# Router products of a Hymba/MoE encoder layer: router weights stationary in four column quarters, one matmul that adds and turns them

## The chip, the cores and the metric

The kernel runs on one core of one Trainium2 chip. The time is device time in microseconds (us) of one execution. The hardware profiler gives one profiled execution, to which all rows below belong.

## The reference

One layer of a bidirectional encoder on 16 meta tokens and 2048 tokens of width 1024. The change lies between the output projection and the choice of experts:

```python
h = h + jnp.concatenate([attn, conv], axis=-1) @ w_out[l]
# moe(rms_norm(h, norm2_g[l]), ...):
logits = t.astype(jnp.float32) @ router_w.astype(jnp.float32) + router_b.astype(jnp.float32)
top_val, top_idx = lax.top_k(logits, TOP_K)          # 4 of 32 experts
gates = jax.nn.softmax(top_val, axis=-1)
# every token then goes through its 4 experts (clamped SwiGLU, D_FF = 1024), summed with the gates
```

All inputs are float32. The router product is (2048 x 1024) @ (1024 x 32).

## The kernel before

The program has five stages, one after the other: `project` (input projection), `attend` (attention and the convolution), `route` (layer norm of the convolution, output projection, residual, norm, router, top 4, places in the slot list), `plan` (a table of passes) and `experts`. Each stage is a block in which TensorE (PE), VectorE (DVE), ScalarE (ACT), GpSimd (POOL) and SyncE (SP) run their own streams, and semaphores alone tie them together.

The change is in `route`. It handles 16 tiles of 128 tokens in a software pipeline written out by hand: each engine has a list of (lag, task), and in its iteration i runs each task of the list, in the list's order, for tile i - lag. PE's list is at line 1308: `project_left` (lag 6), `ranks` (8), `turn` (7), `biases` (8), `variance` (2), `mean` (0), `project_right` (6), `router` (7). So mean exists up to iteration 15, variance up to 17, the projection up to 21, turn and router in iterations 7 to 22.

- `project_left` and `project_right` (L1231 to L1233): 24 float32r matmuls each, one half of the columns of `h @ w_out`, into `op_ps`. The left half of the next tile waits until DVE's `residual` (L1333) has read all of `op_ps`: `wait(pe, h2_ready, t)`.
- `turn` (L1253): eight 128x128 transposes of the normed rows `hn` into `tp_ps`. ACT's `copy_turned` (L1175) copies them to `hnT`, in ACT's iteration t + 8. In ACT's list it stands behind `copy_gates` (L1185) and `root_conv` (L1201), and ahead of `split_high` (L1160).
- `root_conv` waits for the variance of its tile and also for a mean two tiles on: in ACT's iteration t + 8 that is the mean of tile t + 7, which PE makes in its iteration t + 7, the one that holds turn(t).
- `router` (L1265): eight float32 matmuls with a 128x128 block of `hnT` as the stationary operand and 32 columns of router weights `rw` moving. Each appears in the trace as two weight loads and two matmuls. DVE's `pick_top` (L1348) takes the logits.
- `biases` (L1287) is the gated sum of the output biases, `mean` (L1295) and `variance` (L1304) belong to the layer norm of the convolution.
- At the start of `route`, w_out is loaded by SP in eight blocks kk (in two DMAs each for kk below 4), one semaphore for each block. ACT (L1218) and DVE (L1435, L1438) and POOL (L1130) split the blocks in high and low parts, by the steps `[[], [0], [1, 2], [3, 4], [5, 6], [7]]`.

Of the kernel before, what the change touches and what calls it, by code (L numbers as in the profile page):

```python
# [23 lines left out]
ALU = mybir.AluOpType  # L24
ACT = mybir.ActivationFunctionType
# [3 lines left out]
P = 128  # L29
# [903 lines left out]
def route(k):  # L933
# [4 lines left out]
    with ExitStack() as ctx:  # L938
        def sb(name, shape, dt=F32):
            return ctx.enter_context(nc.sbuf_tensor("route_" + name, shape, dt))  # L940
# [36 lines left out]
        logits = sb("logits", [P, EXPERTS])  # L977
        best = two("best", [P, 8])
# [24 lines left out]
        w_loaded = [sem(f"w_loaded{kk}") for kk in range(KD)]  # L1003
# [31 lines left out]
        hnT_ready = sem("hnT_ready")  # L1035
        router_ready = sem("router_ready")
# [14 lines left out]
        root_ready = sem("root_ready")  # L1051
        chain0, chain1, chain2 = sem("vec_chain_norm"), sem("vec_chain_pick"), sem("vec_chain_place")
# [4 lines left out]
        W_STEPS = [[], [0], [1, 2], [3, 4], [5, 6], [7]]  # L1057

        b_low = slice(2 * EXPERTS, 3 * EXPERTS)
        b_raw = x_t[0]  # L1060
        w_raw = h2 + hn + h2b + [hnT[:, :, :].rearrange("p k t -> p (k t)"), x_t[1]]
# [14 lines left out]
        with nc.Block() as block:  # L1076
# [69 lines left out]
            def _(act):  # L1146
# [29 lines left out]

                def exponentials(t, par, m):
                    act.wait_ge(best_ready, t + 1)
                    nc.scalar.activation(powers[par][:, :], best[par][:, 0:TOP], ACT.Exp, bias=neg_best[:, 0:1],
                                         accum_out=power_sum[par][:, :]).then_inc(powers_ready, 1)  # L1180
# [33 lines left out]
                def weight_high(t, par, m):  # L1214
                    for kk in weights_at(t):
                        if kk % 2 == 0:
                            act.wait_ge(w_loaded[kk], 32 if kk < GROUP else 16)
                            nc.scalar.activation(w_high[:, kk, :], w_raw[kk][:, :], ACT.Copy).then_inc(w_high_ready, 1)  # L1218

                pipeline(act, TILES, [(9, copy_gates), (3, root_conv), (8, copy_turned), (6, split_high), (7, square),  # L1220
# [3 lines left out]
            def _(pe):  # L1224
# [23 lines left out]
                def turn(t, par, m):  # L1248
                    pe.wait_ge(hn_ready, t + 1)

                    wait(pe, hnT_ready, t)
                    for kk in range(KD):
                        mm = nc.tensor.transpose(tp_ps[:, kk, :], hn[par][:, kk * P:(kk + 1) * P], k.ident[:, :])  # L1253
                    mm.then_inc(hn_turned, 1)

                def router(t, par, m):
                    if isinstance(t, int) and t == 0:
                        pe.wait_ge(small_loaded, 48)
                    pe.wait_ge(hnT_ready, t + 1)

                    wait(pe, logits_taken, t)
                    wait(pe, gateT_ready, t)
                    wait(pe, rank_taken, t)
                    for kk in range(KD):
                        mm = nc.tensor.matmul(lg_ps[:, 0:EXPERTS], hnT[:, kk, :], rw[:, kk, :],  # L1265
                                              start=kk == 0, stop=kk == KD - 1)
                    mm.then_inc(router_ready, 1)
# [30 lines left out]
                def variance(t, par, m):  # L1298
# [4 lines left out]
                    for c in range(CC):  # L1303
# [4 lines left out]
                unrolled(pe, TILES, [(6, project_left), (8, ranks), (7, turn), (8, biases), (2, variance), (0, mean),  # L1308
                                     (6, project_right), (7, router)])

            @block.vector
            def _(dve):
# [5 lines left out]
                nc.vector.tensor_copy(token[:, :], token_i[:, :])  # L1318
                setup.after(nc.vector.memset(k.count[:, :], 0.0))
# [111 lines left out]
                def weight_parts(t, par, m):  # L1431
                    for kk in weights_at(t):
                        if kk % 2 == 1:
                            dve.wait_ge(w_loaded[kk], 32 if kk < GROUP else 16)
# [605 lines left out]
```

## Time and profile before

| what | us |
|---|---|
| median of 3 runs | 3571.49 (3569.51 to 3578.12) |
| the profiled execution | 3573.76 |
| its span, first to last instruction | 3572.2 |
| of this, `route` with `plan`'s first waits | about 713 to 1045 |
| `experts` | about 1045 to 3572 |
| PE busy over the span | 3444.2 (96%) |
| DVE busy | 2285.4 (64%) |
| ACT busy | 1628.6 (46%) |

Busy time is that of an engine's own instructions; start times are microseconds from the span's start. PE's matmuls are pipelined, so the time between two starts, and not one's duration, is what a stream of them costs.

### The profile page before, as it was taken

To read this page: it belongs to the slowest core of one execution; us is meant where nothing else is said; L and a number is where in the kernel's file an instruction comes from. 1 tells how busy PE (TensorE), PEld (TensorE's weight loads), DVE (VectorE), ACT (ScalarE), POOL (GpSimd) and SP (SyncE) were. 2 spreads that over 40 slices of the span, in tenths; PEclk is the share of its full clock that TensorE was granted. 3 is DMA by queue.
4 is the path that set the end of the run, shared out by engine and by line. 5 is a ranking of instruction groups with operands and counts; after the bars stand their busy time and mean duration, and the time that the engine had idled before them with its cause. 6 is when DMAs were issued, how large, how long until landed. Compare 5 with 4: busy or idle time off the path is not lost.

```text
span 3572.2 us, 61467 instructions
## 1 busy us (share of the span) xinstructions
PE 3444.2 (96%) x22018; PEld 3063.9 (86%) x22018; DVE 2285.4 (64%) x3068; ACT 1628.6 (46%) x2336; POOL 859.0 (24%) x817
## 2 busy tenths in 40 slices
PE   8999989979949999999999999999999999999998
PEld 6777766668838999999999999899999999999997
DVE  2389988657755555555556666566666676676775
ACT  2222269856623333343444444444444454454454
POOL 0000034324422222222222232212222322322222
PEclk9999989989969999999999999999999999999999
DMA  3000000032224555555556666566667667667666
GB/s 114 24 18 24 1 25 0 1 101 101 96 87 152 165 165 160 166 169 170 172 180 184 187 192 194 176 212 211 212 199 236 215 214 237 215 214 233 216 217 192
DMA packets 385384, 539.82 MB, mean 151 GB/s; under 512 B 22386, under 2 KB 288627, under 8 KB 385236
## 3 DMA queue, kind: packets, MB, share of 16 engines
q1 hardware_dynamic: 356516, 454.56, 38.6%
q0 software_dynamic: 25712, 82.50, 10.0%
q10 hardware_dynamic: 3040, 1.14, 0.2%
q8 instruction: 82, 1.34, 0.2%
q14 instruction: 34, 0.28, 0.0%
HBM read 478.74 MB, written 59.38 MB: 151 GB/s over the span
## 4 chain that ended last, share of the span: by engine, by line
PE 69%; DMA 0%; issue 0%; DVE 0%; ACT 0%; POOLq 0%; POOL 0%; ACTq 0%
PE experts_gu_ps L1887 15%; PE experts_gu_ps L1886 15%; PE experts_gu_ps L1888 15%; PE experts_dn_ps L1902 8%; PE experts_dn_ps L1900 8%; PE experts_dn_ps L1901 8%; PE experts_xt_ps L1865 2%; DMA experts_xs<-hn_rows,experts_index 0%; DMA experts_index<-slot_list 0%; DVE experts_wl L1934 0%; ACT experts_wh L1801 0%; POOL experts_xs L1738 0%; POOLq L1594 0%; POOLq L1602 0%; DVE experts_xl L1942 0%
## 5 line engine op out<-in xcount | busy, mean ns | idle before, releaser
L1886 PE MATMUL experts_gu_ps<-experts_xh,experts_wh 128*128 128x256 f32 (+12 forms) x4096 | 1185.7, 289 | 4.6 <-issue 3.0
L1887 PE MATMUL experts_gu_ps<-experts_xl,experts_wh 128*128 128x256 f32 (+12 forms) x4096 | 1186.3, 290 | 0.0
L1888 PE MATMUL experts_gu_ps<-experts_xh,experts_wl 128*128 128x256 f32 (+12 forms) x4096 | 1185.5, 289 | 0.0
L1934 DVE TENSOR_TENSOR experts_wl<-experts_raw,experts_wh 128x2048 fp32r<-128x2048 f32 x388 | 1012.1, 2616 | 193.4 <-ACT experts_wh L1801 193.4
L1886 PEld LDWEIGHTS experts_gu_ps<-experts_xh,experts_wh 128*128 128x128 f32 x4096 | 779.9, 190 | 6.6 <-issue 5.4
L1887 PEld LDWEIGHTS experts_gu_ps<-experts_xl,experts_wh 128*128 128x128 f32 x4096 | 780.2, 190 | 1.2
L1888 PEld LDWEIGHTS experts_gu_ps<-experts_xh,experts_wl 128*128 128x128 f32 x4096 | 779.8, 190 | 0.0
L1801 ACT ACTIVATE experts_wh<-experts_raw 128x2048 fp32r<-128x2048 f32 x388 | 740.3, 1908 | 9.7 <-DMA experts_raw<-in_w_gate_up 9.5
L1968 DVE TENSOR_SCALAR experts_g_act<-experts_gu_ps,bias_gu 128x256 f32<-128x256 f32 (+1 forms) x256 | 137.9, 539 | 633.0 <-PE experts_gu_ps L1888 633.0
L1830 ACT ACTIVATE experts_sg<-experts_g_act 128x256 f32<-128x256 f32 (+1 forms) x256 | 118.3, 462 | 860.0 <-DVE experts_g_act L1968 860.0
L1900 PE MATMUL experts_dn_ps<-experts_wh,experts_ah 128*128 128x512 f32 x1232 | 491.4, 399 | 0.0
L1902 PE MATMUL experts_dn_ps<-experts_wh,experts_al 128*128 128x512 f32 x1232 | 481.8, 391 | 0.0
L1901 PE MATMUL experts_dn_ps<-experts_wl,experts_ah 128*128 128x512 f32 x1232 | 480.2, 390 | 0.0
L1751 POOL TENSOR_TENSOR experts_sg<-experts_g_act,experts_sg 128x256 f32<-128x256 f32 (+1 forms) x256 | 245.6, 959 | 905.9 <-ACT experts_sg L1830 779.6
L198 DVE SCALAR_TENSOR_TENSOR conv<-hc,taps,conv (+2 forms) x480 | 334.4, 762 | 6.0 <-issue 1.6
L1776 POOL DMA_INDIRECT out<-experts_y_rows,experts_kept x77 | 122.2, 1586 | 818.0 <-ACT experts_y_rows L1847 799.2
L1847 ACT ACTIVATE experts_y_rows<-experts_dn_ps,experts_kept 128x512 f32<-128x512 f32 x154 | 106.0, 689 | 388.1 <-PE experts_dn_ps L1902 388.1
L1902 PEld LDWEIGHTS experts_dn_ps<-experts_wh,experts_al 128*128 128x128 f32 x1232 | 231.2, 188 | 50.0
L1901 PEld LDWEIGHTS experts_dn_ps<-experts_wl,experts_ah 128*128 128x128 f32 x1232 | 231.8, 188 | 45.5
L1900 PEld LDWEIGHTS experts_dn_ps<-experts_wh,experts_ah 128*128 128x128 f32 x1232 | 231.6, 188 | 44.3
L448 PE MATMUL project_u_ps<-project_xT,project_w_in 128*128 128x256 f32 (+1 forms) x1152 | 252.0, 375 | 0.0
L448 PEld LDWEIGHTS project_u_ps<-project_xT,project_w_in 128*128 128x128 f32 x1152 | 217.1, 202 | 31.6 <-issue 6.7
(248 smaller groups left out, 3820.4 us busy)
## 6 DMA issues: line engine op xcount, KB each, us to landing
experts_raw<-in_w_gate_up SPq DMA_DIRECT2D x520, 512.0 KB, 4.4
experts_raw<-in_w_down SPq DMA_DIRECT2D x256, 512.0 KB, 4.7
project_x_rows<-in_x SPq DMA_DIRECT2D x16, 512.0 KB, 3.6
route_x_t<-in_x SPq DMA_DIRECT2D x16, 512.0 KB, 4.1
hn_rows<-route_hn SPq DMA_DIRECT2D x16, 512.0 KB, 2.9
out<-route_h2b SPq DMA_DIRECT2D x16, 512.0 KB, 2.6
project_w_in<-in_w_in SPq DMA_DIRECT2D x8, 896.0 KB, 8.8
hn_rows<-attend_zeros SPq DMA_DIRECT2D x3, 512.0 KB
```

The source lines that it names most:

```text
L198: return k.nc.vector.scalar_tensor_tensor(out=k.conv[:, c, ds(first, width)], in0=k.hc[:, c, ds(first + (1 + t), width)], scalar=k.taps[:, ...
L448: return nc.tensor.matmul(u_ps[:, c, half, 0:cols], w_in[:, kk, first:first + P], xT[par][:, kk, 0:cols], start=kk == 0, stop=kk == KD - 1)
L1751: pool.tensor_tensor(sg[f % 2][:, 0:width], g_act[f % 2][:, 0:width], sg[f % 2][:, 0:width], ALU.mult).then_inc(gs_ready, 1)
L1801: nc.scalar.activation(wh[c % 3][:, part * 4:part * 4 + 4, :], raw[of][:, :, :], ACT.Copy) \
L1886: nc.tensor.matmul(o, h[:, kk, at], xh[:, kk, 0:width], start=kk == 0, stop=False)
L1887: nc.tensor.matmul(o, h[:, kk, at], xl[:, kk, 0:width], start=False, stop=False)
L1888: mm = nc.tensor.matmul(o, lo[:, kk, at], xh[:, kk, 0:width], start=False, stop=kk == KD - 1)
L1900: nc.tensor.matmul(o, ah[:, f, at], h[:, f, :], start=f == 0, stop=False)
L1901: nc.tensor.matmul(o, ah[:, f, at], lo[:, f, :], start=False, stop=False)
L1902: mm = nc.tensor.matmul(o, al[:, f, at], h[:, f, :], start=False, stop=f == F - 1)
L1934: nc.vector.tensor_tensor(wl[c % 3][:, ks, :], raw[(2 * c + part) % 3][:, :, :], wh[c % 3][:, ks, :].bitcast(F32), ALU.subtract) \
L1968: nc.vector.tensor_scalar(g_act[f % 2][:, 0:width], gu_ps[:, f % 2, 0, 0:width], bias_gu[:, f, ds(e, 1)], LIMIT, ALU.add, ALU.min) \
```

## The change

The router product is made in two steps. `router_quarters` multiplies with the router weights stationary (32 columns) and the turned rows moving (128 columns): the eight blocks kk go to four column quarters of the array, and so to four groups of 32 rows of `tp_ps[:, 0, :]`, two blocks added in each. ACT copies the result to SBUF (`quarters`, which is `hnT[:, 0, :]`). One more matmul with `quarters` stationary and four stacked identities (`fold`) moving adds the four quarters and turns the result to tokens x experts. On PE `router_quarters` stands between `mean` and `project_right`, `router` stays behind `project_right`. The blocks of w_out share semaphores by step, so each block waits for all DMAs of its step.

```diff
+        fold = sb("fold", [P, EXPERTS])
...
-        w_loaded = [sem(f"w_loaded{kk}") for kk in range(KD)]
+        W_STEPS = [[], [0], [1, 2], [3, 4], [5, 6], [7]]
+        w_loaded = {}
+        for step in W_STEPS[1:]:
+            w_loaded.update(dict.fromkeys(step, sem(f"w_loaded{step[0]}")))
+        w_parts = {kk: 16 * sum(N_KV if other < GROUP else 1 for step in W_STEPS if kk in step for other in step)
+                   for kk in range(KD)}
...
+        quarters = hnT[:, 0, :]
...
+                def copy_quarters(t, par, m):
+                    act.wait_ge(quarters_ready, t + 1)
+                    nc.scalar.activation(quarters, tp_ps[:, 0, :], ACT.Copy).then_inc(quarters_copied, 1)
+
...
-                            act.wait_ge(w_loaded[kk], 32 if kk < GROUP else 16)
+                            act.wait_ge(w_loaded[kk], w_parts[kk])
...
-                pipeline(act, TILES, [(9, copy_gates), (3, root_conv), (8, copy_turned), (6, split_high), (7, square),
+                pipeline(act, TILES, [(9, copy_gates), (3, root_conv), (8, copy_turned), (8, copy_quarters), (6, split_high), (7, square),
...
                     wait(pe, hnT_ready, t)
+                    wait(pe, quarters_copied, t)
...
-                def router(t, par, m):
+                def router_quarters(t, par, m):
                     if isinstance(t, int) and t == 0:
                         pe.wait_ge(small_loaded, 48)
                     pe.wait_ge(hnT_ready, t + 1)
+                    for n in range(2):
+                        for j in range(4):
+                            kk = n * 4 + j
+                            mm = nc.tensor.matmul(tp_ps[j * EXPERTS:(j + 1) * EXPERTS, 0, :], rw[:, kk, :],
+                                                  hnT[:, kk, :], start=n == 0, stop=n == 1,
+                                                  tile_position=(0, j * EXPERTS))
+                    mm.then_inc(quarters_ready, 1)
+
+                def router(t, par, m):
+                    pe.wait_ge(quarters_copied, t + 1)
 
                     wait(pe, logits_taken, t)
                     wait(pe, gateT_ready, t)
                     wait(pe, rank_taken, t)
-                    for kk in range(KD):
-                        mm = nc.tensor.matmul(lg_ps[:, 0:EXPERTS], hnT[:, kk, :], rw[:, kk, :],
-                                              start=kk == 0, stop=kk == KD - 1)
-                    mm.then_inc(router_ready, 1)
+                    if isinstance(t, int) and t == 0:
+                        pe.wait_ge(folded, 1)
+                    nc.tensor.matmul(lg_ps[:, 0:EXPERTS], quarters, fold[:, :], start=True, stop=True) \
+                      .then_inc(router_ready, 1)
...
                 unrolled(pe, TILES, [(6, project_left), (8, ranks), (7, turn), (8, biases), (2, variance), (0, mean),
+                                     (7, router_quarters),
                                      (6, project_right), (7, router)])
...
+                nc.vector.tensor_reduce(fold[:, :], k.ident[:, :].rearrange("p (j e) -> p e j", e=EXPERTS), AX_X, ALU.add) \
+                  .then_inc(folded, 1)
```

On PE, iteration 8 between the turn and the projection's right half, before (`tp_ps` takes the turned rows, `mv_ps` mean and variance, `op_ps` the projection):

```order
L1277 MATMUL route_lg_ps<-ident,route_gate_parts 96x128
L1253 MATMUL route_tp_ps<-ident,route_hn 128x128 x8
L1287 MATMUL route_gb_ps<-route_b_parts,route_gateT 128x512 x2
L1304 MATMUL route_mv_ps<-route_side,route_ones 128x128 x4
L1295 MATMUL route_mv_ps<-conv,route_ones 128x128 x4
L1231 MATMUL route_op_ps<-w_high,route_mixed_high 128x512
```

and now:

```order
L1301 MATMUL route_lg_ps<-ident,route_gate_parts 96x128
L1267 MATMUL route_tp_ps<-ident,route_hn 128x128 x8
L1311 MATMUL route_gb_ps<-route_b_parts,route_gateT 128x512 x2
L1328 MATMUL route_mv_ps<-route_side,route_ones 128x128 x4
L1319 MATMUL route_mv_ps<-conv,route_ones 128x128 x4
L1277 MATMUL route_tp_ps<-route_hnT,route_rw 32x128 x8
L1244 MATMUL route_op_ps<-w_high,route_mixed_high 128x512
```

The eight products with `hnT` stand ahead of the right half of the projection. On PE at that half's end, before (L1265 is the router, `lg_ps` its logits):

```order
L1232 MATMUL route_op_ps<-w_low,route_mixed_high 128x512
L1233 MATMUL route_op_ps<-w_high,route_mixed_low 128x512
L1265 MATMUL route_lg_ps<-route_rw,route_hnT 128x32 x8
L1231 MATMUL route_op_ps<-w_high,route_mixed_high 128x512
L1232 MATMUL route_op_ps<-w_low,route_mixed_high 128x512
```

and now:

```order
L1245 MATMUL route_op_ps<-w_low,route_mixed_high 128x512
L1246 MATMUL route_op_ps<-w_high,route_mixed_low 128x512
L1290 MATMUL route_lg_ps<-route_fold,route_hnT 128x32
L1244 MATMUL route_op_ps<-w_high,route_mixed_high 128x512
L1245 MATMUL route_op_ps<-w_low,route_mixed_high 128x512
```

One matmul stands between the right half of one tile and the left half of the next, where eight stood. On ACT in the same iteration, now (L1214 is `root_conv`, L1184 `copy_turned`, L1188 `copy_quarters`, L1169 `split_high`):

```order
L1198 ACTIVATE route_gateT<-route_lg_ps 96x128
L1214 ACT_TABLE_LOAD
L1214 ACTIVATE route_deviation<-route_mv_ps,eps 128x128
L1184 ACTIVATE route_hnT<-route_tp_ps 128x1024
L1188 ACTIVATE route_hnT<-route_tp_ps 128x128
L1169 ACTIVATE route_mixed_high<-qT 128x512
```

The copy of the turned rows keeps its place behind `root_conv`, and the copy of the quarters is put right behind it.

## Rows read from the trace of the kernel before

**Rows 1.** Busy time of each engine in stretches of `route`: PE, PEld, DVE, ACT, POOL, PEclk, DMA.

```profile
760.00:905.00 145.00, 143.59 (x819) 124.59 (x818) 101.45 (x267) 88.56 (x153) 44.42 (x56) 1.00 0.24 85
```

**Rows 2.** Timeline of PE, iteration 8: start, us, line, count.

```profile
793.35 1.06 PE L1295 MATMUL route_mv_ps<-conv,route_ones 128*128 128x128 f32 x8
794.17 0.48 PE L1231 MATMUL route_op_ps<-w_high,route_mixed_high 128*128 128x512 f32 x1
...
799.53 0.39 PE L1233 MATMUL route_op_ps<-w_high,route_mixed_low 128*128 128x512 f32 x1
799.76 1.86 PE L1265 MATMUL route_lg_ps<-route_rw,route_hnT 128*128 128x32 f32 x16
801.46 0.48 PE L1231 MATMUL route_op_ps<-w_high,route_mixed_high 128*128 128x512 f32 x1
```

**Rows 3.** Timeline of ACT in the same stretch.

```profile
794.48 1.28 ACT L1201 ACT_TABLE_LOAD   x1 [2.85 <-issue]
795.78 0.37 ACT L1201 ACTIVATE route_deviation<-route_mv_ps,eps 128x128 f32<-128x128 f32 x1
796.04 1.02 ACT L1175 ACTIVATE route_hnT<-route_tp_ps 128x1024 f32<-128x1024 f32 x1
```

**Rows 4.** Timeline of DVE at the end of the projection's right half.

```profile
799.96 1.23 DVE L1333 TENSOR_TENSOR route_h<-route_op_ps,route_x_t 128x1024 f32<-128x1024 f32 x1 [1.05 <-PE route_op_ps L1233]
```

**Rows 5.** Timeline of PE, iteration 6, where no router stands between two projections.

```profile
767.77 0.40 PE L1233 MATMUL route_op_ps<-w_high,route_mixed_low 128*128 128x512 f32 x1
769.58 0.47 PE L1231 MATMUL route_op_ps<-w_high,route_mixed_high 128*128 128x512 f32 x1 [1.41 <-DVE route_h L1333]
```

**Rows 6.** Timeline of PE in `attend`: float32 products in two column halves, then transposes.

```profile
702.41 0.88 PE L833 MATMUL attend_o_ps<-attend_pT,attend_v_band 128*64 128x128 f32 x12 [0.89 <-ACT attend_pT L861]
703.09 0.42 PE L833 MATMUL attend_o_ps<-attend_pT,attend_v_meta_rows 128*64 128x128 f32 x4
703.43 1.09 PE L816 MATMUL attend_pt_ps<-ident,attend_probs 128*128 128x128 f32 x8
```

**Rows 7.** Timelines of PE and ACT, iteration 16 (variance but no mean).

```profile
924.74 0.48 PE L1231 MATMUL route_op_ps<-w_high,route_mixed_high 128*128 128x512 f32 x1
...
925.29 1.02 ACT L1175 ACTIVATE route_hnT<-route_tp_ps 128x1024 f32<-128x1024 f32 x1
```

**Rows 8.** Timelines of PE and ACT, iteration 18 (neither variance nor mean).

```profile
954.74 1.03 ACT L1175 ACTIVATE route_hnT<-route_tp_ps 128x1024 f32<-128x1024 f32 x1 [0.60 <-PE route_tp_ps L1253]
...
955.00 0.40 PE L1231 MATMUL route_op_ps<-w_high,route_mixed_high 128*128 128x512 f32 x1
```

**Rows 9.** Timelines of ACT, PE and DVE, last tile (iteration 22).

```profile
1016.98 1.02 ACT L1175 ACTIVATE route_hnT<-route_tp_ps 128x1024 f32<-128x1024 f32 x1 [1.44 <-PE route_tp_ps L1253]
...
1018.06 3.62 PE L1265 MATMUL route_lg_ps<-route_rw,route_hnT 128*128 128x32 f32 x16 [0.26 <-ACT route_hnT L1175]
...
1021.72 0.19 DVE L1348 TENSOR_TENSOR route_logits<-route_lg_ps,route_rb 128x32 f32<-128x32 f32 x1 [2.60 <-PE route_lg_ps L1265]
```

**Rows 10.** Busy time by stretch, around one idle time of PE in `experts`.

```profile
2271.55:2274.59 3.04, 0.01 (x1) 0.01 (x1) 0.00 (x0) 0.69 (x1) 1.52 (x1) 1.00 0.51 100
...
2275.95:2279.36 3.41, 3.41 (x18) 3.41 (x17) 0.00 (x0) 0.00 (x0) 0.00 (x0) 0.50 0.69 129
```

**Rows 11.** Timeline of PE, iteration 6: the projection at the lower clock.

```profile
755.33 0.63 PE L1232 MATMUL route_op_ps<-w_low,route_mixed_high 128*128 128x512 f32 x1
755.75 0.63 PE L1233 MATMUL route_op_ps<-w_high,route_mixed_low 128*128 128x512 f32 x1
```

**Rows 12.** Timelines of DVE and ACT at the start of `route`.

```profile
715.43 0.69 DVE L1418 SCALAR_TENSOR_TENSOR conv<-route_mv_ps,conv 128x512 f32<-128x512 f32 x1 [1.38 <-PE route_mv_ps L1295]
...
722.75 0.70 DVE L1435 CAST w_high<-route_h 128x1024 fp32r<-128x1024 f32 x1 [1.42 <-DMA route_h<-in_w_out]
...
727.65 1.06 ACT L1218 ACTIVATE w_high<-route_hn 128x1024 fp32r<-128x1024 f32 x1 [5.65 <-DMA route_hn<-in_w_out]
...
728.74 1.23 DVE L1438 TENSOR_TENSOR w_low<-route_hn,w_high 128x1024 fp32r<-128x1024 f32 x1 [5.29 <-ACT w_high L1218]
```

More of the change, by code:

```diff
@@ L1035, in route @@
         hnT_ready = sem("hnT_ready")
+        quarters_ready = sem("quarters_ready")
+        quarters_copied = sem("quarters_copied")
         router_ready = sem("router_ready")
@@ L1051, in route @@
         root_ready = sem("root_ready")
+        folded = sem("folded")
         chain0, chain1, chain2 = sem("vec_chain_norm"), sem("vec_chain_pick"), sem("vec_chain_place")
@@ L1056, in route @@
         w_conv = a["w_out"][0, ATTN:].rearrange("(c p) n -> c p n", p=P)
-        W_STEPS = [[], [0], [1, 2], [3, 4], [5, 6], [7]]
         b_low = slice(2 * EXPERTS, 3 * EXPERTS)
         b_raw = x_t[0]
+        quarters = hnT[:, 0, :]
         w_raw = h2 + hn + h2b + [hnT[:, :, :].rearrange("p k t -> p (k t)"), x_t[1]]
@@ L1433, in weight_parts @@
                         if kk % 2 == 1:
-                            dve.wait_ge(w_loaded[kk], 32 if kk < GROUP else 16)
+                            dve.wait_ge(w_loaded[kk], w_parts[kk])
                             nc.vector.tensor_copy(w_high[:, kk, :], w_raw[kk][:, :]).then_inc(w_high_odd, 1)
```

## The prediction

> **What bounds it now.** I read the stretches first. In `route`, while all of the pipeline runs, PE is busy 143.59 of 145.00 us at the full clock, DVE 101.45 and ACT 88.56 [rows 1]: PE's own order sets the time, and every gap put into it is paid. Then PE's timeline over one iteration [rows 2]: the right half of the projection starts at 794.17, its last matmul at 799.53, the router's 16 passes run from 799.76 to 801.46 (1.70 us, 106 ns each), and the next tile's left half starts at once. Then the engines it talks to: ACT, which copies the turned rows [rows 3], and DVE, which must have read `op_ps` before the next left half [rows 4].
>
> **1. The router's old place: gives 0.12 us a tile, not 1.5.** The router was a filler. DVE starts the residual when the right half is done, at 799.96, and is through at 801.19 [rows 4]; PE needs that before the next left half. With the router in between, the step from the last matmul of the right half to the next left half is 801.46 - 799.53 = 1.93 us [rows 2]. Without any router it is 769.58 - 767.77 = 1.81 us, with PE waiting for DVE [rows 5]. The one matmul that now stands there (two passes of 0.11 us) fits into that wait. So of 1.70 us, 0.12 us comes back per tile; 14 tiles (iterations 7 to 20) give 1.7 us.
>
> **2. The new wait for `hnT`: the main term.** `router_quarters` needs the copy of the turned rows before `project_right`; until now PE had the 5.6 us of that half as cover for it. In iterations 7 to 15 the copy cannot be earlier: on ACT it is behind `root_conv`, which waits for the mean that PE makes right ahead of the quarters. Rows: the mean's last pass ends about 794.41 (793.35 + 1.06 [rows 2]); ACT loads its table at 794.48, takes the root at 795.78, and copies from 796.04 to 797.06 [rows 3]. From the copy's start to PE's next start is 1018.06 - 1016.98 = 1.08 us where PE did wait for it [rows 9]. So PE goes on at 796.04 + 1.08 = 797.12 and not at 794.17: 2.95 us in each of nine iterations, 26.5 us. ACT cannot get ahead to shrink it, since the wait is for the same iteration's mean. In iterations 16 and 17 only the variance holds ACT: 925.29 + 1.08 - 924.74 = 1.63 us [rows 7], twice, 3.3 us. In 18 to 21 the turn itself does: 954.74 + 1.08 - 955.00 = 0.82 us [rows 8], four times, 3.3 us. Together 33.1 us.
>
> **3. The quarters themselves: 16 passes.** Old and new form have no row in common, so I bound them. Without overlap of the quarters a pass costs what it does now, 0.106 us: 1.70 us, with a change of tile shape 1.85. Perfect overlap of four would be a quarter of that, 0.43 us. The nearest row is a float32 product with 128 moving columns in two column halves: 12 passes from 702.41 to 703.09, 57 ns each [rows 6]. Its last 4 take until 703.43, 85 ns each, so the way back to the full array costs about 0.1 us. The two passes of a matmul stand one behind the other in the same quarter, so I expect neighbours to overlap in pairs and not four at once: 16 x 0.057 + 0.1 = 1.0 us. The Trainium skill, TensorEngine Tiling (Array Packing), section Theoretical Speedup, promises up to 4x for a dimension of at most 32; by that, as an estimate, this term would be about 0.5 us and the sum 7.5 us lower. The same page, section Tiling Modes, Key Properties, says that a change of mode drains the array, which speaks against a short burst like this one; the slower last passes of the row in `attend` agree. In iterations 7 to 21 the term is 15 x 1.0 = 15.0 us (bounds 6.8 and 27.8).
>
> **4. The last tile.** It already waits for the copy and runs at the lower clock: 16 passes and their end take 1018.06 to 1021.72 until DVE has the logits [rows 9]. Now: twice the 1.0 us, an end of 0.3, a copy of 128x128 on ACT (0.37 at most, the root of the same shape [rows 3]), two slow passes and their end 0.4: 3.1 against 3.66. A gain of 0.6 us (bounds: 1.8 gained, 1.1 lost).
>
> **5. The clock.** An idle time of 1.41 us leaves the clock full ([rows 5]; the matmul behind it takes 0.47 us, as at the full clock [rows 2]). One of 3.04 us in the middle of a full stream, ended at 2274.59, was followed at 2275.95 by 3.41 us at 0.50, which is 1.2 instead of 2.4 GHz [rows 10]. The new idle time, 797.12 - 794.41 = 2.7 us, is nearer to the second. At the lower clock the projection's matmuls start 0.42 us apart [rows 11], against 0.23 [rows 2]: such a fall costs 3.41 x (1 - 0.23/0.42) = 1.55 us. I take seven falls in the nine iterations with the long stall: 10.9 us (bounds none and nine, 0 and 14.0).
>
> **6. Edits at nothing.** The group waits for w_out: only block 1 had a start that hung on its own DMA, 722.75; it now waits for block 2 as well, which ACT took at 727.65. DVE's next step was waiting for ACT's part of block 2 until 728.74 anyway [rows 12], and the cast of 0.70 us ends before that. POOL's low part of block 1 starts 5 us later, but its next one, of block 3, still waits for a cast that DVE makes only after its step on block 2. The sum for `fold` on DVE is one reduction in the 1.38 us in which it waits for PE [rows 12]. ACT's small copy and `split_high` behind it are about 1.5 us later after the turned copy, under the 5.6 us of `project_right`; ACT has 56 us of 145 free [rows 1].
>
> **The sum.** -1.7 + 33.1 + 15.0 - 0.6 + 10.9 = +56.7 us. The profiled execution took 3573.76 us, 2.27 above the median of 3571.49; the difference is put on the median: **3628 us**, +1.6%. With the low ends of terms 3 to 5 it is +36 us (3607); with the high ends +75 us (3646).
>
> **Rivals.**
> - *The clock stays full.* The idle time is shorter than the 3.04 us one, and work is dense around it. Everything else as above: +45.8 us, 3617. Chance 0.22. The rows on both sides of 2.7 us leave it open.
> - *The quarters do not overlap.* The two passes of a matmul may keep each quarter to itself, or a drain may follow each: term 3 becomes 27.8 and term 4 is a loss of 1.1; +71 us, 3643. Against it: two halves do overlap [rows 6]. Chance 0.12.
> - *The stall is much shorter*, because the copy is ready nearer to the mean's end than I read (ACT's table load slipping ahead of the wait, say): 1.28 us less in eleven iterations, and no fall of the clock, +32 us, 3603. Against it: in each full iteration the load starts after the mean [rows 3]. Chance 0.04.
> - *Faster.* The copy is in time and the next left half does not hang on DVE: then per tile 1.70 goes, 0.22 and a well-packed 0.43 come, and 16 x 1.05 = 17 us are gained, 3555. It decides where PE's two waits, for `hnT` and for the residual, are under 1.05 us together. That is what the Trainium skill's recipe of swapping stationary and moving operand with column tiling (TensorEngine Tiling (Array Packing), section Performance Considerations) would give for 32 columns. Against it: rows 3 and rows 5 each show one of the two waits. Chance 0.03.
> - *The change does not do what it says*: the tile position is not taken, or the profile shows full arrays. The time would be that of no overlap, 3643; its chance is in that case's. *No net change*, by a cover for the stall that I have not seen: 0.03.
>
> **How the numbers follow.** The forecast has 0.56, the other slower cases 0.38. Any slower case is over +30 us, and 0.3% of the time, about what a measurement of this kernel can tell from no change, is 11 us: slower 0.94, same 0.03, faster 0.03. The range goes from the low ends (3603, where the short stall also lies) to 3647.
>
> **What would show it.** In an iteration from 7 to 15 PE idles 2.7 us ahead of the products with `hnT`, released by ACT's copy; the 16 passes take about 1 us; PE idles about 1.3 us ahead of the next left half, released by DVE's residual; the iteration grows from 16.4 to 20 us or more; half-clock stretches appear in most of the nine; iterations 18 to 20 grow by 1.7 us. `experts` keeps its length. I am wrong if the copy is done when PE comes to it, or if the passes take 1.7 us.

## The result, and the profile of the changed kernel

| | before | changed |
|---|---|---|
| median, us | 3570.89 (3569.51 to 3578.12, 4 runs) | 3620.43 (3618.55 to 3622.41, 4 runs) |
| profiled execution, us | 3573.76 | 3618.55 |
| its span, us | 3572.2 | 3616.0 |
| first projection matmul (L1231, now L1244) starts at | 753.48 | 753.59 |
| last start of a bias product (L1287, now L1311) | 1027.45 | 1073.12 |
| between these two | 273.97 | 319.53 |
| first gate and up product of `experts` (L1886, now L1913) | 1084.62 | 1130.30 |

The changed kernel is slower: ratio 1.0135, 95% interval 1.0119 to 1.0151. The two profiled executions differ by 44.8 us. Between the first projection matmul and the last bias product of `route` the difference is 45.6; the first of the two starts 0.1 us later than before, and from the second to the end of the span the kernel is 1.9 us shorter, of which about 1.5, by the estimate of the prediction's term 5, is the fall of the clock in `experts` [rows 10], which its trace does not have. The stages ahead and behind keep their length otherwise.

What PE waits for in that stretch (the waits of PE, 760 to 1050 us, changed kernel; us in total, times, longest):

```profile
PE route_tp_ps L1277 <- ACT route_hnT L1184: 28.2, 15, 2.8
PE route_op_ps L1244 <- DVE route_h L1360: 19.8, 15, 1.4
PE route_lg_ps L1297 <- DVE route_gate_parts L1405: 1.2, 3, 0.4
```

Before, PE had waited 1.4 us for the residual, once. Now ACT's copy of the turned rows costs 28.2 us. The second row is not a cost of its own: it is the time that the old router product had filled.

PE's timeline in iterations 8 and 9 of the changed kernel, to be read against [rows 2]:

```profile
801.97 0.64 PE L1277 MATMUL route_tp_ps<-route_hnT,route_rw 128*32 128x128 f32 x16 [2.70 <-ACT route_hnT L1184]
802.55 0.50 PE L1244 MATMUL route_op_ps<-w_high,route_mixed_high 128*128 128x512 f32 x1
...
807.93 0.39 PE L1246 MATMUL route_op_ps<-w_high,route_mixed_low 128*128 128x512 f32 x1
808.16 0.30 PE L1290 MATMUL route_lg_ps<-route_fold,route_hnT 128*128 128x32 f32 x2
809.74 0.47 PE L1244 MATMUL route_op_ps<-w_high,route_mixed_high 128*128 128x512 f32 x1 [1.27 <-DVE route_h L1360]
...
818.04 1.06 PE L1319 MATMUL route_mv_ps<-conv,route_ones 128*128 128x128 f32 x8
821.79 1.08 PE L1277 MATMUL route_tp_ps<-route_hnT,route_rw 128*32 128x128 f32 x16 [2.70 <-ACT route_hnT L1184]
822.81 0.80 PE L1244 MATMUL route_op_ps<-w_high,route_mixed_high 128*128 128x512 f32 x1
...
829.17 0.39 PE L1246 MATMUL route_op_ps<-w_high,route_mixed_low 128*128 128x512 f32 x1
```

Iteration 8: 2.70 us idle ahead of the quarters, 0.58 us for their 16 passes, 5.38 us for the right half, and 1.81 us from its last matmul to the next left half. Iteration 9 has the same idle time, but the quarters take 1.02 us and the right half 6.36: the clock fell at 821.53. ACT in iteration 9 is in the order of [rows 3], each step behind the mean:

```profile
819.17 1.28 ACT L1214 ACT_TABLE_LOAD   x1 [2.72 <-issue]
820.46 0.37 ACT L1214 ACTIVATE route_deviation<-route_mv_ps,eps 128x128 f32<-128x128 f32 x1
820.73 1.01 ACT L1184 ACTIVATE route_hnT<-route_tp_ps 128x1024 f32<-128x1024 f32 x1
```

In iteration 12 it is not; the load of the table starts when the variance is ready, 0.7 us ahead of the mean's end at 881.58:

```profile
880.84 1.28 ACT L1214 ACT_TABLE_LOAD   x1 [1.92 <-PE route_mv_ps L1328]
```

The clock, from the busy time by stretch (behind the length and the busy times of five engines stands the granted clock, here 0.50) for three of the five falls:

```profile
821.53:824.94 3.41, 3.15 (x21) 2.35 (x22) 1.17 (x2) 1.52 (x4) 1.92 (x2) 0.50 0.31 113
862.49:865.90 3.41, 2.97 (x21) 2.17 (x22) 0.85 (x2) 1.73 (x4) 1.91 (x2) 0.50 0.41 155
903.45:906.86 3.41, 3.33 (x22) 2.44 (x23) 1.23 (x2) 1.36 (x4) 1.76 (x2) 0.50 0.38 138
```

They come in iterations 7, 9, 11, 13 and 15, where PE's idle time is 2.70 to 2.79 us: four begin 0.1 to 0.4 us before that idle time ends, the fifth 0.14 us after it. The same idle time in iterations 8 and 10 came with none, nor did one of 1.89 us in 12 and 14.

### The profile page after: what moved, and what is told of

Same layout as the page of the kernel before. It is cut to its first block, busy times and chain, and to the rows that moved or that the text cites. A ratio compares the mean times of both kernels' runs of the same rounds, so it can differ in the third digit from the quotient of the medians.

```text
span 3616.0 us, 61549 instructions
## 1 busy us (share of the span) xinstructions
PE 3439.7 (95%) x22050; PEld 3048.8 (84%) x22050; DVE 2287.9 (63%) x3069; ACT 1632.8 (45%) x2352; POOL 852.9 (24%) x817
## 4 chain that ended last, share of the span: by engine, by line
PE 68%; DMA 0%; issue 0%; DVE 0%; ACTq 0%; ACT 0%; POOLq 0%
PE experts_gu_ps L1915 14%; PE experts_gu_ps L1914 14%; PE experts_gu_ps L1913 14%; PE experts_dn_ps L1929 8%; PE experts_dn_ps L1927 8%; PE experts_dn_ps L1928 8%; PE experts_xt_ps L1892 2%; DMA experts_index<-slot_list 0%; DMA experts_xs<-hn_rows,experts_index 0%; DVE experts_wl L1961 0%; ACTq L1716 0%; DVE experts_xl L1969 0%; ACT experts_xh L1834 0%; POOLq L1629 0%; POOLq L1759 0%
## 5 line engine op out<-in xcount | busy, mean ns | idle before, releaser
L1913 PE MATMUL experts_gu_ps<-experts_xh,experts_wh 128*128 128x256 f32 (+12 forms) x4096 | 1185.2, 289 | 3.5 <-issue 1.9
L1913 PEld LDWEIGHTS experts_gu_ps<-experts_xh,experts_wh 128*128 128x128 f32 x4096 | 779.2, 190 | 5.5 <-issue 4.3
L448 PEld LDWEIGHTS project_u_ps<-project_xT,project_w_in 128*128 128x128 f32 x1152 | 217.2, 202 | 31.6 <-issue 6.7
```

Of the source, the lines that this page charges most:

```text
L448: return nc.tensor.matmul(u_ps[:, c, half, 0:cols], w_in[:, kk, first:first + P], xT[par][:, kk, 0:cols], start=kk == 0, stop=kk == KD - 1)
L1913: nc.tensor.matmul(o, h[:, kk, at], xh[:, kk, 0:width], start=kk == 0, stop=False)
```

## The experiments

"Stretch" below is from the first projection matmul to the last bias product in the profile. At both of its ends the granted clock is 0.50 for a time that differs between the profiles: from the first projection matmul on it is so for 3.0 us (e9) to 6.0 us (e4), and the last tile runs at 0.50 in some and partly at 1.00 in others. That moves a stretch by one or two us for reasons that have nothing to do with the edit. Each kernel's ratio is to runs of the kernel before on the same chip.

| kernel | median us | ratio, 95% interval | stretch us |
|---|---|---|---|
| before | 3570.5 to 3571.8 | | 273.97 |
| changed | 3620.43 | 1.0135 (1.0119 to 1.0151) | 319.53 |
| e1, copy ahead | 3583.96 | 1.0034 (1.0021 to 1.0047) | 285.96 |
| e2, filler | 3610.68 | 1.0109 (1.0093 to 1.0124) | 312.76 |
| e3, half router | 3692.44, not comparable | | 271.92 |
| e4, quarters behind | 3570.20 | 0.9997 (0.9988 to 1.0007) | 272.21 |
| e5, waits and fold | 3572.97 | 1.0004 (0.9994 to 1.0013) | 274.78 |
| e6, split residual | 3567.58 | 0.9988 (0.9979 to 0.9997) | 269.62 |
| e7, e1 and e6 | 3572.76 | 1.0005 (0.9996 to 1.0014) | 273.47 |
| e9, loop order | 3623.21 | 1.0147 (1.0132 to 1.0163) | 322.94 |
| e10, all | 3559.97 | 0.9966 (0.9954 to 0.9978) | 261.77 |
| e11, frame of e10, old router | 3568.20 | 0.9992 (0.9983 to 1.0001) | 270.02 |

**e1: the copy of the turned rows ahead of root_conv.**

```diff
-                pipeline(act, TILES, [(9, copy_gates), (3, root_conv), (8, copy_turned), (8, copy_quarters), (6, split_high), (7, square),
+                pipeline(act, TILES, [(9, copy_gates), (8, copy_turned), (3, root_conv), (8, copy_quarters), (6, split_high), (7, square),
```

> The changed kernel with one move: on ACT copy_turned stands ahead of root_conv. Theory (the wait for hnT behind root_conv and the mean is the main term): in iterations 7 to 17 the copy ends about 793.2 against a need at 794.2 in the old timeline, so the 2.7 and 1.37 us idle times of PE ahead of the quarters vanish (28 us) and with them all five falls of the clock (7.4 us); 0.8 us stay in iterations 18 to 21. Time 3620 - 36 = 3584 us. Rival (the quarters themselves, by changes of tile shape, are the cost): under 5 us gained, 3615 or more. Second rival: root_conv now comes 1 us later and DVE's centre and scaling hold back mean or variance; then a new idle time of PE ahead of L1328, 3595 or more.

Measured 3583.96 us. PE's waits in e1, 760 to 1010 us, and its timeline around the quarters of iteration 8:

```profile
PE route_op_ps L1244 <- DVE route_h L1360: 19.8, 15, 1.4
PE route_tp_ps L1277 <- ACT route_hnT L1184: 1.9, 3, 0.6
```

```profile
795.13 1.06 PE L1319 MATMUL route_mv_ps<-conv,route_ones 128*128 128x128 f32 x8
796.12 0.65 PE L1277 MATMUL route_tp_ps<-route_hnT,route_rw 128*32 128x128 f32 x16
796.69 0.51 PE L1244 MATMUL route_op_ps<-w_high,route_mixed_high 128*128 128x512 f32 x1
```

The wait is gone, the clock stays at 1.00 from 758 us to the end of the projections, and one move on another engine gives back 36.5 of 49.5 us. What is left is the quarters, and an idle time of 0.6 us ahead of them in iterations 18 to 21: the iterations 8 to 10 of e1 take 17.06 to 17.08 us where the kernel before took 16.42. The mean's eight passes end in a step of 0.99 us and not 0.82, so the entry into the quarters costs 0.17 us where no wait hides it. Neither rival holds.

**e2: the idle time filled, the wait left.** Eight matmuls whose result the projection overwrites, tiles 0 to 8:

```diff
+                def filler(t, par, m):
+                    for n in range(8 if t < 9 else 0):
+                        nc.tensor.matmul(op_ps[:, 512:1024], mixed_high[1 - par][:, 0, :], w_high[:, 0, 512:1024],
+                                         start=True, stop=True)
...
-                                     (7, router_quarters),
+                                     (7, filler), (7, router_quarters),
```

> The changed kernel with eight extra 128x512 float32r matmuls in iterations 7 to 15, between mean and the wait for hnT; they write the half of op_ps that the projection's right half then starts anew, so they only fill the idle time. 8 x 0.229 = 1.83 us of the 2.7 us. Theory (the falls come from the long idle time, and cost 7.4 us in the five iterations that have one): no fall at 0.50 between 757 us and the end of the projections, everything else as it was, 3620 - 7 = 3613 us; the quarters still start at the same distance from the mean. Rival (the falls come from something else, such as the quarter-shaped products): the falls stay and the time is 3620 us. Rival 2: the filler delays the quarters; each full iteration is up to 1.8 us longer, 3636 us.

Measured 3610.68 us; the stretch is 6.8 us shorter. From the turn of iteration 7 to the last projection matmul it is 7.4 us shorter; the clock at the first end of the stretch adds 1.2 us to e2's, and the last end takes 0.6 off it. PE's timeline in iteration 8 of e2, and its busy time and clock up to the end of the projections:

```profile
799.39 1.06 PE L1324 MATMUL route_mv_ps<-conv,route_ones 128*128 128x128 f32 x8
800.20 2.09 PE L1272 MATMUL route_op_ps<-w_high,route_mixed_high 128*128 128x512 f32 x8
803.14 0.65 PE L1282 MATMUL route_tp_ps<-route_hnT,route_rw 128*32 128x128 f32 x16 [0.85 <-ACT route_hnT L1184]
...
760.70:1050.80 290.10, 255.41 (x1492) 209.09 (x1490) 172.05 (x480) 149.75 (x264) 86.70 (x108) 1.00 0.22 79
```

From the mean to the quarters 3.75 us as in the changed kernel, with 0.85 us idle and not 2.70, and no fall of the clock from 761 us to the end of the projections. The products that fill it are thrown away; the kernel is faster for the work. So the falls belong to the idle time, and the five of them cost about 7 us.

**e3: only half of the router product, in the kernel before.** The sum over blocks 4 to 7 is left out, so other experts are chosen and `experts` does other work; the whole time says nothing here, and only the stretch counts.

```diff
-                    for kk in range(KD):
+                    for kk in range(KD // 2):
                         mm = nc.tensor.matmul(lg_ps[:, 0:EXPERTS], hnT[:, kk, :], rw[:, kk, :],
-                                              start=kk == 0, stop=kk == KD - 1)
+                                              start=kk == 0, stop=kk == KD // 2 - 1)
```

> The kernel before with only four of the eight blocks of the router product (the other half of the sum is left out, so other experts are chosen and the experts stage may change its passes; the route stage is what counts). Theory (the router's old place was cover for DVE's residual): the step from the last projection matmul to the next left half goes from 1.93 to 1.81 us and no lower, with PE waiting for DVE; the stretch from the first projection to the last bias product is 14 x 0.12 = 1.7 us shorter plus up to 1.8 us in the last tile. Rival (PE's work adds up): 0.85 us a tile, 13 us shorter.

The stretch is 2.05 us shorter, and not 13. PE's timeline, router and next left half:

```profile
816.83 0.97 PE L1265 MATMUL route_lg_ps<-route_rw,route_hnT 128*128 128x32 f32 x8
818.40 0.47 PE L1231 MATMUL route_op_ps<-w_high,route_mixed_high 128*128 128x512 f32 x1 [0.60 <-DVE route_h L1333]
```

Half of the product leaves 0.60 us idle: the other half had cost next to nothing where it stood.

**e4: the quarters behind the right half.** The products are those of the change, in the old router's place:

```diff
-                                     (7, router_quarters),
-                                     (6, project_right), (7, router)])
+                                     (6, project_right), (7, router_quarters), (7, router)])
...
-(8, copy_quarters), (6, split_high)
+(6, split_high), (8, copy_quarters)
```

> The changed kernel with the quarters moved on PE from ahead of project_right to behind it, directly before the folding matmul, and on ACT copy_quarters moved behind split_high. Same products, same order of sums. Theory: no idle time ahead of the quarters and no falls; behind the right half PE needs 0.58 us for the quarters, about 0.4 us for ACT's copy and 0.25 us for the last matmul, which fits under the 1.81 us in which it waits for DVE's residual anyway. Time 3571 - 1.7 (router's old place) - 1.2 (last tile) = 3568 us, 3566 to 3574. Rival: two trips through ACT are slower than the residual, the step is 2.3 us or more, 3576 us or more.

```profile
801.57 0.40 PE L1246 MATMUL route_op_ps<-w_high,route_mixed_low 128*128 128x512 f32 x1
801.89 0.64 PE L1277 MATMUL route_tp_ps<-route_hnT,route_rw 128*32 128x128 f32 x16
802.93 0.41 PE L1290 MATMUL route_lg_ps<-route_fold,route_hnT 128*128 128x32 f32 x2 [0.40 <-ACT route_hnT L1188]
803.37 0.47 PE L1244 MATMUL route_op_ps<-w_high,route_mixed_high 128*128 128x512 f32 x1
```

Behind the right half of the projection quarters, ACT's copy and folding together take 1.80 us, what the residual takes anyway [rows 5]. 3570.20 us: no difference from the kernel before. So the loss of the change is all in the place of `router_quarters` and its copy, and the packed form by itself is worth nothing behind the right half.

**e5: the shared semaphores and fold alone**, put into the kernel before (the first two edits of the change and the reduction, which nothing reads).

> The kernel before with only the shared semaphores for the blocks of w_out (each waits for all DMAs of its step) and the reduction that makes fold, which nothing reads. Theory: both cost nothing, since DVE's step on block 2 starts when it did and the reduction lies in an idle time of 1.4 us; the first projection matmul starts at 753.5 +- 0.3 and the time is 3571 +- 3 us. Rival: the chain of block 1 delays POOL's w_low and with it the first projection by 2 to 5 us, and the time is 3573 to 3576 us.

3572.97 us, ratio 1.0004 (0.9994 to 1.0013). The interval leaves room for a cost of up to 4.6 us, so the time alone cannot tell the theory from the low end of the rival. The first projection matmul starts at 753.99, outside the 753.5 +- 0.3 that was expected, but inside what the other kernels show (751.4 to 755.1); ACT's split of block 0, whose wait the edit leaves as it was, is already 0.56 us late (718.98 against 718.42). The chain itself can be read in the changed kernel, on DVE and POOL:

```profile
726.33 0.69 DVE L1462 CAST w_high<-route_h 128x1024 fp32r<-128x1024 f32 x1 [5.10 <-DMA route_hn<-in_w_out]
...
727.18 2.34 POOL L1139 TENSOR_TENSOR w_low<-route_h,w_high 128x1024 fp32r<-128x1024 f32 x1 [13.30 <-DVE w_high L1462]
733.47 3.26 POOL L1139 TENSOR_TENSOR w_low<-route_hn,w_high 128x1024 fp32r<-128x1024 f32 x1 [3.95 <-DVE w_high L1462]
```

Block 1 is cast at 726.33 where it was cast at 722.75, and POOL starts on it 3.6 us later. POOL's next block starts at 733.47, against 733.45 before: the delay has gone into an idle time.

**e6: the residual in two halves**, in the kernel before, so that the next left half waits for the left columns alone (ACT's waits for the same semaphores are counted in halves too, not shown):

```diff
-                    wait(pe, h2_ready, t)
-                    project_out(t, par, 0)
+                    wait(pe, h2_ready, 2 * t - 1)
+                    project_out(t, par, 0).then_inc(proj_ready, 1)
...
                 def project_right(t, par, m):
+                    wait(pe, h2_ready, 2 * t)
                     project_out(t, par, 1).then_inc(proj_ready, 1)
...
-                    nc.vector.tensor_tensor(h2[par][:, :], op_ps[:, :], x_t[par][:, :], ALU.add).then_inc(h2_ready, 1)
+                    for half in range(2):
+                        dve.wait_ge(proj_ready, 2 * t + (half + 1))
+                        cols = slice(half * 512, (half + 1) * 512)
+                        nc.vector.tensor_tensor(h2[par][:, cols], op_ps[:, cols], x_t[par][:, cols], ALU.add) \
+                          .then_inc(h2_ready, 1)
```

> The kernel before with DVE's residual in two halves of 512 columns, the left one free to run during project_right; project_left of the next tile waits for the left half alone, project_right for the right one. The router product is in its old form and place. Theory: the wait for DVE behind the right half disappears, and the step from the last projection matmul to the next left half is the router's 1.70 us plus its own 0.23 of a matmul, 1.93 us as before, or 0 to 0.1 us less; about 0 to 3 us gained in all, 3568 to 3571 us. Rival (a longer DVE stream delays the ranks): 3574 us or more.

3567.58 us; the stretch is 4.3 us shorter, 1.3 more than expected. The router's step is 1.93 us as before. What the edit took away are the 1.41 us of [rows 5], three waits of 0.25 to 0.4 us for DVE ahead of the ranks in the last iterations, and 0.5 us of the wait ahead of the last tile. Another 1.2 us is not its work: the last tile's router product ran at the full clock here (2.01 us until DVE had the logits) and at 0.50 in the kernel before (3.66 us [rows 9]):

```profile
1012.90:1014.90 2.00, 1.95 (x16) 1.83 (x16) 0.97 (x2) 0.00 (x0) 1.70 (x2) 1.00 0.13 48
```

**e7: e1 and e6 together**, in the changed kernel.

> The changed kernel with copy_turned ahead of root_conv and with the residual in two halves. Theory: now nothing holds the next left half but the 0.25 us of the folding matmul, so the router's old time is really freed: 1.27 to 1.44 us of idle time go in each of 14 iterations, but DVE's chain to gate_parts (about 6.6 us from the residual's start) then ends last for the ranks and takes about 1 us of it back in each. Against e1 (3584 us) 5 to 18 us gained, 3566 to 3579 us, with new idle time of PE ahead of the ranks matmuls (L1297 and its like). Rival (the residual is not what holds the left half): 3584 us.

3572.76 us. PE's waits, 760 to 1008 us:

```profile
PE route_lg_ps L1298 <- DVE route_gate_parts L1409: 7.8, 12, 1.3
PE route_tp_ps L1278 <- ACT route_hnT L1184: 2.5, 4, 0.6
```

The 19.8 us for the residual are gone and 7.8 us for DVE's gate chain have come: the freed time moves on to the next chain, as expected.

**e10: cover for both.** e7 with the right half of the projection cut in three on PE:

```diff
+                def project_begin(t, par, m):
+                    wait(pe, h2_ready, 2 * t)
+                    project_out(t, par, 1, range(2))
+
+                def project_cover(t, par, m):
+                    project_out(t, par, 1, range(2, 4))
...
-                unrolled(pe, TILES, [(6, project_left), (8, ranks), (7, turn), (8, biases), (2, variance), (0, mean),
-                                     (7, router_quarters),
+                unrolled(pe, TILES, [(6, project_left), (6, project_begin), (8, ranks), (7, turn), (8, biases), (2, variance), (0, mean),
+                                     (6, project_cover), (7, router_quarters),
```

> As e7, with the right half of the projection cut in three on PE: blocks 0 and 1 ahead of the ranks (1.4 us for DVE's chain), blocks 2 and 3 ahead of the quarters (1.4 us for the copy of the turned rows in iterations 18 to 21), blocks 4 to 7 where project_right stood. Theory: no idle time over 0.3 us in iterations 7 to 20, no fall of the clock; the packed form then saves 1.70 + 0.1 - 0.58 - 0.22 = about 1.0 us a tile against the kernel before, 14 us, and 1 us in the last tile: 3556 us (3552 to 3562), faster than both kernels. Rival (DVE's or ACT's chain bounds the shortened iteration): 3562 to 3570 us with idle time elsewhere.

3559.97 us, ratio 0.9966 (0.9954 to 0.9978): faster than both kernels. PE's timeline at the end of iteration 10 and in iteration 11:

```profile
832.14 0.30 PE L1297 MATMUL route_lg_ps<-route_fold,route_hnT 128*128 128x32 f32 x2
832.33 0.47 PE L1244 MATMUL route_op_ps<-w_high,route_mixed_high 128*128 128x512 f32 x1
...
844.06 0.40 PE L1246 MATMUL route_op_ps<-w_high,route_mixed_low 128*128 128x512 f32 x1
844.39 0.64 PE L1284 MATMUL route_tp_ps<-route_hnT,route_rw 128*32 128x128 f32 x16
844.96 0.50 PE L1244 MATMUL route_op_ps<-w_high,route_mixed_high 128*128 128x512 f32 x1
845.30 0.39 PE L1245 MATMUL route_op_ps<-w_low,route_mixed_high 128*128 128x512 f32 x1
...
847.59 0.40 PE L1246 MATMUL route_op_ps<-w_high,route_mixed_low 128*128 128x512 f32 x1
847.82 0.30 PE L1297 MATMUL route_lg_ps<-route_fold,route_hnT 128*128 128x32 f32 x2
848.18 0.47 PE L1244 MATMUL route_op_ps<-w_high,route_mixed_high 128*128 128x512 f32 x1
848.50 0.39 PE L1245 MATMUL route_op_ps<-w_low,route_mixed_high 128*128 128x512 f32 x1
```

There is no idle time over 0.3 us in iterations 7 to 20, but 3556 was expected. An iteration is 15.64 to 15.68 us in 8 to 10 and in 15, and 15.81 to 15.86 in 11 to 14. Against a stream of projection matmuls 0.23 us apart, the quarters of iteration 11 add 0.10 on entry, 0.57, and 0.11 on the way back (845.30 - 844.96 = 0.34), the folding matmul 0.36 and 0.09: 1.23 us in all, not the 0.80 of the estimate. The folding matmul takes 0.31 to 0.36 in iterations 11 to 14 alone, where DVE is through with the left half of its residual later (at 848.04 in iteration 11, 0.14 us ahead of the next left half); in the others it takes 0.15 to 0.19, and the sum is 1.02 to 1.06.

**e11: the order of e10 with the old router.** The kernel before, with e6 and `project_begin`, but without `project_cover` and without the move on ACT, which serve the quarters alone.

> The kernel before with the residual in two halves and blocks 0 and 1 of project_right ahead of the ranks, as in e10_all, but with the router in its old form and place and no change on ACT. It tells which part of the 12 us that e10_all gained in the route stage is the packed product. Theory (the packed product is worth about 1.0 us a tile once nothing hides it): this kernel has the router's 1.70 us in each tile and no idle time; its stretch from the first projection matmul to the last bias product is 269 to 272 us against 261.8 of e10_all, its time 3566 to 3569 us. Rival (the gain of e10_all came from the new order alone): 262 to 264 us for the stretch and 3560 us.

Stretch 270.02 us, iteration 16.42 us, 3568.20 us. So of the 12.2 us by which e10's stretch is shorter than the kernel's before, 8.3 come with the packed product and its two helpers, once nothing hides what it frees and the copy is ready; the rest comes with the split residual. e11's last tile ran partly at the full clock, as e6's did, and e10's at 0.50, so 8.3 is rather too low. By iteration, e10 is shorter than e11 by 0.74 to 0.79 us in 7 to 10 and 15 to 17, by 0.56 to 0.61 in 11 to 14 and by 0.2 to 0.65 in 18 to 20, and 0.8 us goes back to a longer wait for DVE's gate chain behind the last projection.

**e9: the loops of the quarters exchanged.**

```diff
-                    for n in range(2):
-                        for j in range(4):
+                    for j in range(4):
+                        for n in range(2):
```

> The changed kernel with the two loops of the quarters exchanged: both products of one column quarter follow one another (blocks 0, 4, 1, 5, 2, 6, 3, 7), so that neighbours in the stream no longer alternate over the four quarters. In the changed kernel the 16 passes take 0.58 us. Theory (passes overlap only where neighbours lie in different quarters, in the order of the program): pairs at best, 0.8 to 1.0 us for the 16 passes, 16 x 0.3 = 5 us more, 3625 us. Rival (the engine picks passes over a longer stretch of its stream): 0.58 us as before and 3620 us.

The 16 passes take 0.60 us and not 0.8 to 1.0:

```profile
802.45 0.67 PE L1277 MATMUL route_tp_ps<-route_hnT,route_rw 128*32 128x128 f32 x16 [2.70 <-ACT route_hnT L1184]
803.05 0.50 PE L1244 MATMUL route_op_ps<-w_high,route_mixed_high 128*128 128x512 f32 x1
```

My theory of neighbours in the program's order falls; the 16 passes take what the rival said, though the trace does not show how the engine comes to it. The time, 3623.21 us (3619.47 to 3626.64), overlaps with the changed kernel's and tells the two apart as little as the forecasts of 3625 and 3620 do. The stretch is 3.4 us longer than the changed kernel's: 0.025 us in each of 15 products, and 23.9 us at 0.50 (six falls, one of them 6.83 us long) where that had five falls of 3.41 us, 17.1 us together; the two more are 3.0 us at 1.5 each. Which idle times come with a fall differs between these two kernels though both have the same ones.

## Why the prediction was right, and where it was off

The sum was +56.7 us; the stretch shows +45.6, the medians +49.5. By the number alone the first rival, 3617 us with the clock full, is nearer to 3620.43 than the forecast of 3628; it is the five falls in the trace that decide against it. Terms 3 and 5 were both too large, and that was the gap. By its terms, from the profile of the changed kernel:

| term | predicted | measured |
|---|---|---|
| 1, the router's old place | -1.7 | -1.3 |
| 2, the wait for `hnT` | +33.1 | +31.6 |
| 3, the quarters | +15.0 | +8.7 |
| 4, the last tile | -0.6 | -1.2 |
| 5, the clock | +10.9 | +7.4 |
| sum | +56.7 | +45.2 |

Two bounds were added up wrongly, and nothing rests on it: 15 x 0.43 is 6.5 and not 6.8, and the high ends give +74 and not +75.

**Term 1** held: 1.80 us now stands where 1.93 stood, in ten of 14 iterations. In iterations 11 to 14 the step is 1.97 us in both kernels, which I had not looked at: there DVE starts its residual 0.60 us behind the last projection matmul and not 0.43, and PE waits for it in the kernel before as well, so nothing at all came back. These are the four iterations for which DVE's list runs inside the `Fori` loop that `pipeline` makes, and not in its unrolled parts; that the loop is the reason is not tested. e3 and e4 show the reason, the residual: half of the product can go, or the packed form stand in its place, and the time stays.

**Term 2** held, and e1 shows it: with the copy ahead of `root_conv` the time falls by 36 us. The working had one wrong statement, "ACT cannot get ahead". In iterations 12 and 14 it did: the table load went ahead of the wait for the mean, which saves 0.8 us each; both times it is the second half of a pass through ACT's `Fori` loop. It does so in the kernel before as well:

```profile
859.38 1.28 ACT L1201 ACT_TABLE_LOAD   x1 [1.90 <-PE route_mv_ps L1304]
```

The mean of that iteration started at 859.06 and took 1.06 us. I had read one iteration and taken it for nine; one of my rivals named just this slip and its 1.28 us, and was given 0.04 for all of them.

**Term 3** was the mis-sized one: 1.0 us for the 16 passes, measured 0.58. The step that failed is "I expect neighbours to overlap in pairs and not four at once". The starts in the changed kernel at the full clock come in groups of four within 20 ns, the second group 133 ns behind the first and the others 109 ns apart. So four passes run at a time: my low end of 0.43 us, with 0.14 more at its ends. The factor in the Trainium skill, TensorEngine Tiling (Array Packing), section Theoretical Speedup, was the better guide here: 0.58 against 1.70 us is a factor of 2.9. Its other rule, that a change of mode drains the array (Tiling Modes, Key Properties), agrees with e1 and e10, where 0.17 and 0.10 us are lost on entry; in the changed kernel the wait for the copy hides it. The way back is no such sign: the first step of the projection behind the quarters is 0.34 us, but 0.31 or 0.32 behind the mean and the router of the kernel before too, where the mode stays the same.

**Term 4**: a gain of 1.5 us until DVE has the logits (2.15 us, not 3.66), of which 1.2 are left when the gates are ready. The slow quarters took 1.08 us, not 2.0.

**Term 5**: five falls, not seven, 0.9 to 1.2 us in each right half and 0.4 us in each group of quarters, 1.5 us a fall as predicted. The seven were a choice and not worked out from a row, and e9 shows how little the count is fixed. e2 shows that they come from the idle time, and e1, which keeps the quarters and has none, that they do not come from the quarters.

**Term 6** held: POOL was 3.6 us later on block 1 and 0.02 us later on its next one. What was named to show the whole, an iteration of 20 us or more, came in 7, 9, 11, 13 and 15 (20.9 to 21.7 us); 8 and 10 took 19.8 and 12 and 14 only 19.2, and iterations 18 to 20 grew by 1.3 to 1.5 us and not by 1.7.

The profiled execution was the fastest of the four of the changed kernel. Why the median lies 1.9 us above it, more falls of the clock or something else, is open: only that execution has a trace.

## What to carry to other kernels

A product whose operand comes back through another engine should be placed where that engine is already done, and one iteration's timeline of that engine tells it: here the copy stood behind a wait for work that PE does right ahead of the new consumer. Shortening a piece of work that covers a wait gives nothing until the wait is shortened too; then the next chain has to be given time as well, and each of these takes its own move. With all three, the packed form was worth 0.74 to 0.79 us of a 16.4 us iteration, and 0.56 to 0.61 in four of them. Nor does one iteration stand for all: where the other engines run a loop and PE an unrolled list, their starts lay differently in four of fourteen.

## What was not expected of the hardware

- 16 float32 passes of 128 moving columns on four quarters took 0.58 us, whether the program alternated the quarters or put both products of one quarter side by side (0.60). Which pass ran beside which can't be read from the starts alone.
- Equal idle times of 2.7 us come with a fall of the granted clock to 0.50 for 3.41 us in some iterations and not in others; throwing eight useless matmuls into them made the kernel 10 us faster at the median.
- The table load of ScalarE, which belongs to an activation behind two waits in the program, started after the first and 0.7 us before the second was met, in the second half of each pass of one loop, in both kernels.
